# Latent mixer: the search step's six-number update moved from VectorE to GpSimd

### What is the reference?

```python
idx_score = jnp.einsum('bqhs,bqh->bqs', jax.nn.relu(sc), wi.astype(jnp.float32))
idx_score = jnp.where(chunk_mask(q_pos, k_pos)[None], idx_score, -jnp.inf)
_, sel = lax.top_k(idx_score, topk)          # mixer A: which keys each query may see (256)
...
logits = logits * (B_NOPE + B_ROPE) ** -0.5  # mixer B: plain softmax attention, 8 heads
p = jax.nn.softmax(logits, axis=-1).astype(v.dtype)
out = jnp.einsum('bhqs,bshd->bqhd', p, v)
```

### Which lines change?

The settling leaves VectorE. GpSimd does it in its own loop: in turn i, behind the two multiplications that normalise unit i, it settles the steps counted in turn i-1. In place of the copy-where of L1427 the update is written as sums: the step to add is kept with its sign in `flip`, halved in each step, and added where the comparison held. A settling of step 1 or later is six instructions instead of three. `next_float`, VectorE's first work after the search, now waits for the last settling.

```diff
             counted = {"dve": sem("counted_dve"), "act": sem("counted_act")}
-            settled, cand_ready = sem("settled"), sem("cand_ready")
+            flip = sb("flip", [P, n_top], mybir.dt.int32)
+            settled, cand_ready, flipped = sem("settled"), sem("cand_ready"), sem("flipped")
...
+            def settle(step):
+
+                for by, n in (("dve", BY_DVE), ("act", n_top - BY_DVE)):
+                    pool.wait_ge(counted[by], FROM + n * (step + 1))
+                room = top["ok"][:].bitcast(F32)
+                g.tensor_tensor(room, top["limit"][:], top["cnt"][:], ALU.subtract).then_inc(settled, 1)
+                pool.wait_ge(settled, FROM + 4 * step + 1)
+                if step:
+                    g.tensor_scalar(top["cand"][:], room, 0.0, None, ALU.is_ge).then_inc(settled, 1)
+                    pool.wait_ge(settled, FROM + 4 * step + 2)
+                    g.tensor_tensor(top["cand"][:], top["cand"][:], flip[:], ALU.mult).then_inc(settled, 1)
+                    pool.wait_ge(settled, FROM + 4 * step + 3)
+                    g.tensor_tensor(top["bits"][:], top["bits"][:], top["cand"][:], ALU.add).then_inc(settled, 1)
+                    if step + 1 < STEPS:
+                        g.tensor_scalar(flip[:], flip[:], 0.5, None, ALU.mult).then_inc(flipped, 1)
...
+                if step + 1 < STEPS:
+                    pool.wait_ge(settled, FROM + 4 * step + 4)
+                    pool.wait_ge(flipped, FROM + step + 1)
+                    g.tensor_tensor(top["cand"][:], top["bits"][:], flip[:], ALU.add).then_inc(cand_ready, 1)
+
             for i, (p, t) in enumerate(order):
                 n, w = queries(t), key_tile(t)[0]
                 for h in range(2):
...
                     pool.wait_ge(rcp_done[h], FROM + i + 1)
                     g.tensor_scalar(pr, pr, rr[0:n, c:c + 1], 1.0, ALU.mult, ALU.mult).then_inc(prob_ready[h], 1)
+                if mla and i:
+                    for step in SEARCH_AT[i - 1]:
+                        settle(step)
...
-                if mla and len(SEARCH_AT[i]) > 1:
-                    settle(SEARCH_AT[i][0])
...
-                if mla and SEARCH_AT[i]:
-                    settle(SEARCH_AT[i][-1])
                 if mla and i == SEARCH_ENDS + 1:
+                    dve.wait_ge(settled, FROM + 4 * STEPS)
                     next_float()
```

More of the change, by code:

```diff
@@ L1096, in _ @@
                 return
+            def settle(step):
[12 more added lines that the diff above has]
+                        g.tensor_scalar(flip[:], flip[:], 0.5, None, ALU.mult).then_inc(flipped, 1)
+                else:
+                    g.tensor_scalar(top["bits"][:], room, 0.0, 1.0, ALU.is_ge, ALU.subtract).then_inc(settled, 2)
+                    g.tensor_scalar(flip[:], room, 0.0, 2.0, ALU.is_ge, ALU.mult).then_inc(settled, 1)
+                    pool.wait_ge(settled, FROM + 4)
+                    g.tensor_scalar(flip[:], flip[:], 1.0, float(1 << 30), ALU.subtract, ALU.mult).then_inc(flipped, 1)
+                if step + 1 < STEPS:
+                    pool.wait_ge(settled, FROM + 4 * step + 4)
+                    pool.wait_ge(flipped, FROM + step + 1)
+                    g.tensor_tensor(top["cand"][:], top["bits"][:], flip[:], ALU.add).then_inc(cand_ready, 1)
             for i, (p, t) in enumerate(order):
@@ L1418, in count_below @@
                                      accum_out=top["cnt"][:, j:j + 1]).then_inc(counted["dve"], 1)
[L1420 to L1432, removed]
             def not_above(columns):
```

### What did one profiled run look like?

The page is one execution under the profiler, slowest core; times in us unless marked ns, Lnnn a source line. Parts: engine busy times, 40 slices in busy tenths (PEclk is TensorE's granted clock), DMA queues, the critical chain, the costliest instruction groups (busy, mean ns, idle before and its releaser), DMA issues. The chain is left out here.

```text
span 3006.4 us, 49479 instructions
## 1 busy us (share of the span) xinstructions
PE 2833.9 (94%) x18462; PEld 2368.9 (79%) x18462; DVE 2018.3 (67%) x3648; ACT 1412.2 (47%) x2850; POOL 532.4 (18%) x410
## 2 busy tenths in 40 slices
PE   8986997999999999899999899999899999999998
PEld 6762564668899999788799566865688999998787
DVE  5447999865867776677631565139857777767777
ACT  5335996552444344433243455348724444444333
POOL 0000222420011110465000231000000111114551
PEclk9996999999999999999999999999999999999999
DMA  4111001021233323654411201120112333326442
GB/s 154 46 36 29 14 14 50 2 65 67 75 97 104 107 97 96 235 172 129 168 51 46 92 2 53 56 77 2 58 74 61 101 109 99 104 91 227 154 130 103
DMA packets 203120, 259.04 MB, mean 86 GB/s; under 512 B 27100, under 2 KB 132180, under 8 KB 202900
## 3 DMA queue, kind: packets, MB, share of 16 engines
q1 hardware_dynamic: 202900, 256.10, 25.8%
HBM read 177.90 MB, written 77.64 MB: 85 GB/s over the span
## 5 line engine op out<-in xcount | busy, mean ns | idle before, releaser
L247 PE MATMUL X<-up_th,high 128*128 128x272 f32 x1232 | 356.4, 289 | 4.1 <-ACT up_U L2287 2.9
L249 PE MATMUL X<-up_th,low_r 128*128 128x272 f32 x1232 | 355.2, 288 | 0.0
L247 PEld LDWEIGHTS X<-up_th,high 128*128 128x128 f32 x1232 | 232.2, 188 | 8.3 <-ACT up_U L2287 6.1
L2248 POOL TENSOR_TENSOR up_sum<-up_U 128x512 f32<-128x512 f32 x20 | 33.4, 1669 | 1131.9 <-DVE up_U L2399 1131.9
L249 PEld LDWEIGHTS X<-up_th,low_r 128*128 128x128 f32 x1232 | 231.9, 188 | 0.0
L2381 DVE SCALAR_TENSOR_TENSOR up_cv<-up_G,tap,up_cv 128x1024 f32<-128x1024 f32 (+1 forms) x176 | 130.3, 782 | 136.9 <-ACT up_cv L2296 135.3
L247 PE MATMUL up_x<-up_th,up_high 128*128 128x272 f32 x704 | 202.9, 288 | 1.4 <-DVE up_low_r L1859 1.4
L249 PE MATMUL up_x<-up_th,up_low_r 128*128 128x272 f32 x704 | 203.7, 289 | 0.0
L248 PE MATMUL X<-sums_r,high 128*128 128x272 f32 x528 | 152.0, 288 | 0.0
L247 PE MATMUL up_y<-up_th,up_high 128*128 128x272 f32 x528 | 151.9, 288 | 0.0
L249 PE MATMUL up_y<-up_th,up_low_r 128*128 128x272 f32 x528 | 151.6, 287 | 0.0
(11 more groups left out here) (581 smaller groups left out, 8665.6 us busy)
## 6 DMA issues: line engine op xcount, KB each, us to landing
scratch_a<-up_U SPq DMA_DIRECT2D x44, 544.0 KB, 2.7
low<-in_w_up_dram SPq DMA_DIRECT2D x44, 512.0 KB, 5.1
up_low<-in_w_up_dram SPq DMA_DIRECT2D x44, 512.0 KB, 4.9
scratch_s<-up_sum SPq DMA_DIRECT2D x80, 256.0 KB, 2.0
b_f<-in_w_down_dram SPq DMA_DIRECT2D x40, 512.0 KB, 4.4
a_lo_p_f<-scratch_s SPq DMA_DIRECT2D x40, 512.0 KB, 4.2
a_lo_p_f<-scratch_a SPq DMA_DIRECT2D x30, 512.0 KB, 4.5
scratch_att<-out_x SPq DMA_DIRECT2D x16, 512.0 KB, 2.6
```

The lines of the kernel that those rows point to most:

```text
L247: nc.tensor.matmul(out, lh, rh, start=first, stop=False, skip_group_check=on_top)
L249: return nc.tensor.matmul(out, ll, rh, start=False, stop=last, skip_group_check=on_top)
L2248: g.tensor_tensor(t0, a21, a22, ALU.add).then_inc(pair_summed, 1)
```

### How fast was the old version?

| what | value |
|---|---|
| median of 3 runs | 3007.72 us (3005.83 to 3008.99) |
| the profiled execution, its own time | 3008.22 us |
| its span in the trace | 3006.4 us |
| latent mixer, from its first score to the end of its last turn | about 302 to 500 us of the span |
| stretch that holds counts and settlings of steps 1 to 31 | 311 to 476 us |

### Faster or slower?

About level: a run takes 0.28% more time than it did.

The changed kernel takes 3016.72 us (median of 14 runs, 3013.21 to 3022.70) and the kernel before 3007.64 us (14 runs): a ratio of 1.0028, 95% interval 1.0021 to 1.0035. Two of the 14 runs before took 3959 and 6797 us; they stand in the median and not in the ratio. By the medians the change is slower by 9.1 us. The forecast was 3017.

The account below looks back on a forecast made before the run. The prediction took ScalarE to bound the latent mixer's search. To the profiled 3008.2 us it added 9.2 us of ScalarE's waits and removed nothing, making 3017.4; with the median 0.5 us lower it forecast 3017 us, range 3006 to 3035.

Parts of the forecast that it names:

- the sum: Whole kernel: profiled 3008.2 us, nothing removed on the path, 9.2 us of ScalarE's waits added, giving 3017.4 us.
- ScalarE has no pause, so the relief of VectorE is worth at most 2.3 us: Latent mixer's search: gain limited to ScalarE's 1.5 us of idleness plus 0.8 us from the last settling.
- the path runs along ScalarE: Search stretch, 311 to 476 us: ScalarE, busy for 163.5 of 165 us, sets the pace.
- S is 2.1 us: GpSimd's settling: time from the last count's end to the new candidate, 2.1 us, bounds 1.35 to 3.0.
- ScalarE's counts wait 5.6 to 12.8 us, 9.2 in the middle, in some 20 places: Search's 31 step boundaries: ScalarE's other work covers too little of GpSimd's settling; the missing cover is 9.2 us.
- The late normalising is about cancelled by VectorE's relief, and the granted clock stays: Search: later tiles use up VectorE's 0.8 us a step in some turns, not in others; TensorE's clock stays near full.
- the worked unit: Unit 11: delayed normalising followed to scores ending at 367.8 us, losing VectorE's 0.8 us and 0.5 us more.
- The tests named ahead: Profile after: VectorE's busy time down about 25 us, candidate after 2.1 us, TensorE's waits for normalised tiles above 2.2 us.
- the conditions under which I called the forecast wrong: Settling chain under 1.5 us, ScalarE's own busy time shrinking, or TensorE becoming the engine ScalarE waits for.
- Hidden after all: Search: GpSimd's chain takes 1.7 us or less, gains meet the missing cover; -2 to +4 us, 3006 to 3012; chance 0.27.
- Faster: Search: VectorE sets the pace at 18 of 31 boundaries, each giving 0.8 us; 14 us gained, 2994; chance 0.08.
- Much slower: Search: GpSimd's chain takes 3 us or late normalising delays every turn; 20 to 35 us lost, 3028 to 3043; chance 0.15.

Follow-up runs that it names:

- without settling: The kernel before with VectorE's settlings left out from step 1 on, so every count runs against the same candidate: 3007.21 us, ratio 1.0001.
- longer settling: The changed kernel with three more dependent two-input GpSimd additions at the head of each settling from step 1 on: 3031.66 us, ratio 1.0086.
- shorter settling: The changed kernel with halving and bit sum made before the counts are waited for, four instructions behind them instead of six: 3008.95 us, ratio 1.0004.
- shorter settling with four counts: The changed kernel with four instead of six instructions behind the counts and the 384-wide count moved from ScalarE to VectorE: 3010.14 us, ratio 1.0004.
- VectorE not spared: The changed kernel with three idle VectorE instructions in the places, kinds and waits of its old settling: 3018.68 us, ratio 1.0037.
- late normalising without settling: The kernel before without VectorE's settlings from step 1 on, plus six idle GpSimd instructions behind the counts: 3010.77 us, ratio 1.0017.
- four counts on VectorE: The changed kernel with the 384-wide tile's count moved from ScalarE to VectorE: 3017.54 us, ratio 1.0046.

### Why was the prediction right, and where it was not?

The number was right to 0.3 us, the sign and the cause (GpSimd's longer chain, paid by ScalarE's idle time) too. But the sum was right because two errors met, and that it met the median this closely is luck: the traced mixer holds 6.8 of the 9.1 us.

*ScalarE has no pause, so the relief of VectorE is worth at most 2.3 us.* Held: without settling the time is at 1.0001 and the mixer 2.4 us shorter. The sentence that the path runs along ScalarE was too strong, though. Moving 15 us of its work to VectorE didn't help, and tiles that came late to TensorE cost time with ScalarE's work unchanged.

*S is 2.1 us.* It is 1.73. The durations from the two lines were good: 0.20 us with two inputs as worked out, 0.24 with one instead of 0.27. The gap of 0.15 us from one pair of rows was not: between dependent instructions of this chain it is mostly 0.08 to 0.09 (356.30 to 356.39, 356.63 to 356.71, 356.91 to 356.99), 0.15 only ahead of the last (357.39 to 357.55 by the rounded rows), and the halving (L1112) waits for nothing and starts while the one ahead still ends. The rule of the Trainium skill, "GPSIMD Engine Reference", section "Elementwise — side-by-side cycle accounting", from which I estimated 60 ns of fixed cost and an S of 1.1 us, isn't borne out in that use: the two-input form took 0.20 us and S was 1.73.

*ScalarE's counts wait 5.6 to 12.8 us, 9.2 in the middle, in some 20 places.* They wait 2.4 us in 7 places. This term of the sum was four times too large, because S was: for an S of 1.7 the prediction's own working gave 2 to 5 us (under its rivals), and the runs with S at 1.25 and 2.6 us show 0.4 and 11.7 us of this wait. Priced by the mixers, the late candidate is 3.2 us.

*The late normalising is about cancelled by VectorE's relief, and the granted clock stays.* This is the step that failed. The late tiles cost 6.0 us of mixer against 2.4 of relief, so 3.6 us were left where the sum had nothing. In the worked unit I followed the delay of a tile to the scores and the peak, but not to TensorE's pause ahead of it. The pause of 1.29 us in turn 10 was followed by 6.8 us at half clock, the scores and the expanded keys came late, and ScalarE waited 2.2 us there. Filling that pause gave 3 us back, and making it alone in the kernel before cost 3 to 4 us. Put together, 3.2 us (what one late tile adds to the mixer before) and 3.4 us (what the mixer with the pause filled has over the one before) make 6.6 of the 6.8 us that the mixer grew. That they add up in this way is worked out from profiled executions, one of each kernel.

*The tests named ahead.* VectorE's busy time fell by 29 us over the kernel (25 forecast for the search; the settling's own instructions add up to 25.7, and the rest lies in other stages). TensorE's waits for normalised tiles rose as said, to 9.9 us. One of the conditions under which I called the forecast wrong came true: ScalarE waits longer for TensorE (4.0 us for keys) than for GpSimd (2.4).

*The rivals.* "Hidden after all" asked for an S of 1.7 or less; S is close to that, and the wait for the candidate is the 2 to 5 us that this rival gave it. What it left out are the late tiles. With S at 1.25 it comes true: 1.0004. "Faster" fell with the kernel without settling. Its 18 boundaries at which VectorE's count ends last are those where it does so by more than 0.1 us; by the ends of the records there are 23, which would have made its price larger, not its case better. "Much slower" is what the longer settling shows, at 2.6 us, close to the point of 2.5 that I gave.

*Open.* Why some pauses bring a half clock and others don't (below). What bounds the search once ScalarE is eased without loading VectorE. What the stretches at 391 and 442 us cost in the kernel before. The part of the 9.1 us between the medians that the two traces don't hold.

### What carries over to other kernels?

Before small dependent work is put ahead of something on a lightly loaded engine, follow the thing behind it as far as the work itself: here the normalised tile that came 1.3 us late cost as much as the candidate for which the chain was built. Price a delay at TensorE by the pause that it makes there and by what the clock may do behind it, and test that with one delayed tile and with one filled pause, which are edits of a few lines; look in the trace whether the fill sits in the pause. And an engine that is busy for 99% of a stretch bounds what can be gained elsewhere, but moving its work to another engine need not help; shortening the chain through GpSimd did (four instructions behind the counts instead of six).

### What did the runs show of the hardware?

- A GpSimd instruction on 128 by 6 numbers takes 195 to 203 ns with two inputs and 235 to 247 ns with one; from start to start of a dependent pair it is 0.28 to 0.33 us in the chain shown, and 0.39 to 0.40 from the halving to the new candidate, as a rule.
- TensorE's granted clock fell to half for 6.8 us behind pauses of 1.21, 1.26 and 1.29 us ahead of unit 10 (in three kernels), 1.2 to 1.3 us after the pause's end. It stayed full behind one of 0.62 us in the same place (the shorter settling) and when the pause of the changed kernel was filled. But a pause doesn't settle it. In that same place it fell for only 3.4 us behind 1.33 and 1.37 us (shorter settling with four counts, VectorE not spared), and stayed full behind 1.08 us (late normalising without settling) and even 2.08 us (four counts on VectorE). All these are read from one trace of each kernel. Elsewhere, in the shorter settling one of 0.94 us at unit 19 was followed by half clock, and 0.93 and 0.92 us at 464 and 468 us were not; in the kernel before 2.10 and 1.96 us were, and 1.89 us ahead of 340.8 was not.
